# Hybrid decoder block: the bfloat16 copy of the rnn's convolved input on VectorE in place of ScalarE

**Trace summary.** How to read it: one execution, slowest core, us unless ns; L and a number is a source line. 1 busy time by engine, 2 the same in 40 slices (tenths; PEclk the granted TensorE clock), 3 DMA queues, 4 the chain that set the end, 5 groups by cost and what they waited for, 6 DMA issues and landing times.

```text
span 1583.8 us, 25170 instructions; the slowest of 8 cores (1575.6 to 1583.8 us)
## 1 busy us (share of the span) xinstructions
PE 1504.0 (95%) x6848; PEld 671.8 (42%) x6848; DVE 1146.2 (72%) x1726; ACT 894.4 (56%) x1455; POOL 85.9 (5%) x299
## 2 busy tenths in 40 slices
PE   5877998999999999999999999999999999998996
PEld 2323443444444444444444444444444444443442
DVE  4886897558994689847996489956898479955435
ACT  4983883249842687338852488425974378523212
POOL 1110110000100000000000000000000000000000
PEclk9988998999999999999999999999999999999998
DMA  9997999656699853447435474345634454423641
GB/s 180 266 196 198 230 216 205 158 180 221 155 227 226 256 195 128 172 158 242 145 129 180 141 232 150 132 172 202 210 128 164 150 190 143 153 83 132 204 146 68
DMA packets 44345, 279.56 MB, mean 177 GB/s; under 512 B 5040, under 2 KB 5040, under 8 KB 17840
## 3 DMA queue, kind: packets, MB, share of 16 engines
q1 hardware_dynamic: 39168, 242.30, 45.4%
q0 software_dynamic: 5040, 35.65, 14.4%
HBM read 269.54 MB, written 44.04 MB: 198 GB/s over the span
## 4 chain that ended last, share of the span: by engine, by line
PE 71%; DVE 10%; issue 8%; ACT 6%; DMA 4%; DVEq 1%; ACTq 0%; SPq 0%; POOL 0%; POOLq 0%
PE bank L694 43%; PE bank L640 18%; PE bank L668 8%; ACT s_rg L700 2%; DMA s_x<-x 2%; DVE s_ybf L829 2%; DMA s_mring<-wf 1%; DVE s_rt L829 1%; DVE s_acc L829 1%; DVE s_x L970 1%; ACT s_z L700 1%; DVE s_rg L890 1%; DMA s_mring<-ws 1%; PE bank L650 1%; PE bank L649 1%
## 5 line engine op out<-in xcount | busy, mean ns | idle before, releaser
L694 PE MATMUL bank<-s_hTb,s_fring 128*128 128x512 bf16 x2048 | 462.6, 380 | 3.0 <-DVE s_rt L829 3.0
L694 PE MATMUL bank<-s_z,s_fring 128*128 128x512 bf16 x2048 | 458.1, 381 | 4.5 <-ACT s_z L700 4.5
L640 PE MATMUL bank<-s_hTa,s_mring 128*128 128x512 bf16 x1664 | 388.1, 382 | 17.2 <-DVE s_hTa L829 12.6
L700 ACT ACTIVATE s_z<-s_rt 128x512 bf16<-128x512 f32 x256 | 158.7, 627 | 272.5 <-DVE s_rt L829 272.4
L694 PEld LDWEIGHTS bank<-s_z,s_fring 128*128 128x128 bf16 x2048 | 201.3, 98 | 249.2 <-issue 10.9
L694 PEld LDWEIGHTS bank<-s_hTb,s_fring 128*128 128x128 bf16 x2048 | 200.4, 98 | 246.3 <-issue 6.5
L970 DVE TENSOR_TENSOR s_x<-bank,s_x 128x512 f32<-128x512 f32 x256 | 174.6, 686 | 123.7 <-PE bank L694 122.9
L640 PEld LDWEIGHTS bank<-s_hTa,s_mring 128*128 128x128 bf16 x1664 | 163.2, 98 | 220.1 <-issue 28.6
L829 DVE SCALAR_TENSOR_TENSOR s_rt<-bank,s_nB 128x512 f32<-128x512 f32 x256 | 174.6, 687 | 85.3 <-PE bank L694 82.0
L700 ACT ACTIVATE s_rg<-s_rg 128x1024 f32<-128x1024 f32 (+1 forms) x240 | 171.6, 735 | 34.8 <-DVE s_rg L829 31.4
L700 ACT ACTIVATE s_sq<-s_x 128x512 f32<-128x512 f32 x154 | 94.2, 626 | 164.8 <-DVE s_x L950 87.9
(11 more groups left out here) (101 smaller groups left out, 1110.5 us busy)
## 6 DMA issues: line engine op xcount, KB each, us to landing
s_fring<-ws SPq DMA_DIRECT2D x104, 1024.0 KB, 5.9
s_mring<-ws SPq DMA_DIRECT2D x47, 1024.0 KB, 6.4
s_fring<-wf POOLq DMA_DIRECT2D x28, 1024.0 KB, 14.8
s_mring<-ws SPq DMA_DIRECT2D x28, 768.0 KB, 4.8
ws<-s_fring SPq DMA_DIRECT2D x20, 1024.0 KB, 15.4
s_x<-x SPq DMA_DIRECT2D x32, 512.0 KB, 9.3
y<-s_x SPq DMA_DIRECT2D x32, 512.0 KB, 4.8
s_mring<-wf POOLq DMA_DIRECT2D x3, 1024.0 KB, 20.6
```

The lines of the kernel that those rows point to most:

```text
L640: mm = e.matmul(bank_of(c, pos)[:], lhsT=wv[:, k, k0:k0 + 128], rhs=hTa[:, k, :], start=(k == 0), stop=(k == 7))
L694: mm = e.matmul(bank[:], lhsT=wv[:, k, f0:f0 + 128], rhs=rhs, start=(k == 0), stop=(k == 7))
L700: return e.activation(out=out, in_=in_, func=func, **kw)
```

**Starting point.**

| what | value |
|---|---|
| time, median of 3 | 1589.98 us |
| profiled execution, its time | 1585.29 us |
| its span, slowest core | 1583.8 us |
| PE / DVE / ACT / POOL busy | 1504.0 / 1146.2 / 894.4 / 85.9 us |
| granted TensorE clock, cores | 0.983 to 0.986 |

**Reference program.**

```python
def causal_dwconv(x, w):
    k_len = w.shape[0]
    s = x.shape[1]
    xp = jnp.pad(x, ((0, 0), (k_len - 1, 0), (0, 0)))
    y = w[0] * xp[:, 0:s]
    for k in range(1, k_len):
        y = y + w[k] * xp[:, k:k + s]
    return y

def rg_lru(x, w_a, b_a, w_x, b_x, lam):
    r = jax.nn.sigmoid(block_diag_linear(x, w_a, b_a).astype(jnp.float32))
    i = jax.nn.sigmoid(block_diag_linear(x, w_x, b_x).astype(jnp.float32))
    log_a = -LRU_C * r * jax.nn.softplus(-lam.astype(jnp.float32))
    a = jnp.exp(log_a)
    mult = jnp.sqrt(-jnp.expm1(2.0 * log_a))
    bx = mult * (i * x.astype(jnp.float32))
    ...
    _, h = lax.associative_scan(combine, (a, bx), axis=1)
    return h.astype(x.dtype)

def reference(...):
        h = rmsnorm(x, norm_mix_g[l])
        u = jnp.einsum('bsd,dc->bsc', h, w_in[l])
        gate_b, gate_c, v, x_r, g = jnp.split(u, split_pts, axis=-1)
        y_conv = gate_b * causal_dwconv(gate_c * v, conv_w[l])
        xr = causal_dwconv(x_r, rnn_conv_w[l]) + rnn_conv_b[l]
        y_rnn = rg_lru(xr, w_a[l], b_a[l], w_x[l], b_x[l], lru_lambda[l])
        y_rnn = y_rnn * jax.nn.gelu(g)
        y = jnp.concatenate([rmsnorm(y_conv, g_norm_conv[l]),
                             rmsnorm(y_rnn, g_norm_rnn[l])], axis=-1)
        x = x + jnp.einsum('bsc,cd->bsd', y, w_out[l])
        h = rmsnorm(x, norm_mlp_g[l])
        z = jnp.square(jax.nn.relu(jnp.einsum('bsd,df->bsf', h, w_mlp_in[l])))
        x = x + jnp.einsum('bsf,fd->bsd', z, w_mlp_out[l])
    return rmsnorm(x, final_norm_g)
```

**Patch.** The step `xrb` moves from ScalarE's program to VectorE's, for all 64 tiles, at the same place in the list of steps. Its two waits stay (for the third tap of its tile, and for the matmuls that read the buffer two tiles before), and TensorE waits for VectorE's semaphore in place of ScalarE's.

```diff
@@ tensor
                     elif kind == "bd":
                         J = 8 * c + i
-                        e.wait_ge(a_xrb, J + 1)
+                        e.wait_ge(v_xrb, J + 1)
@@ scalar
-                    elif kind == "xrb":
-                        e.wait_ge(v_tap, 3 * J + 3)
-                        if J >= 2:
-                            e.wait_ge(p_bd, J - 1)
-                        act(xrb[i % 2][:], acc_of(c, i), AF.Copy).then_inc(a_xrb, 1)
@@ vector
+                    elif kind == "xrb":
+                        e.wait_ge(v_tap, 3 * J + 3)
+                        if J >= 2:
+                            e.wait_ge(p_bd, J - 1)
+                        e.tensor_copy(out=xrb[i % 2][:], in_=acc_of(c, i)).then_inc(v_xrb, 1)
```

More of the change, by code:

```diff
@@ L436, in build @@
         a_rs = {k: sem("a_rs" + k) for k in "ABFRC"}
-        a_gel, a_xh, a_tap, a_xrb = sem("a_gel"), sem("a_xh"), sem("a_tap"), sem("a_xrb")
+        a_gel, a_xh, a_tap = sem("a_gel"), sem("a_xh"), sem("a_tap")
         a_ex, a_l1, a_rr, a_aa, a_l2, a_e3 = (sem("a_" + k) for k in ("ex", "l1", "rr", "aa", "l2", "e3"))
@@ L442, in build @@
         v_sqA = sem("v_sqA")
-        v_gel, v_y = sem("v_gel"), sem("v_y")
+        v_gel, v_y, v_xrb = sem("v_gel"), sem("v_y"), sem("v_xrb")
         v_cv, v_ct, v_cy, v_ysR, v_ysC = (sem("v_" + k) for k in ("cv", "ct", "cy", "ysR", "ysC"))
```

**Predicted.** The prediction took TensorE to set the pace from chunk 2 on, with chunk 0's chain a separate stage. From 1590.0 us it took 3.5 off in chunk 0 and added 1.0 in steady chunks: 1587.5 us, range 1582 to 1594.

**After the run.** New time over old: 1.0065, so slower.

The kernel takes 1599.65 us, the median of 5 runs (1598.3 to 1601.42), against 1589.98 us before. The ratio is 1.0065, with a 95% interval of 1.005 to 1.008: it became slower by 9.7 us. The forecast was 1587.5 us, with a range of 1582 to 1594. In some executions, of most kernels here, the cores of one die show a lower granted clock and the time is longer (once 1844 us for the kernel before, with one die at 0.83 in place of 0.98), so all times and ratios are those of the other executions.

The account below looks back on a forecast made before the run.

Parts of the forecast that it names:

- TensorE sets the pace from chunk 2 on: Steady mixer part from chunk 2: TensorE busy 95.49 of 96 us, so a faster helper gives back at most half a microsecond.
- a steady VectorE at 81 of 96 us has room: Steady chunks: VectorE can take the added copies, put at 3 to 4 us per chunk.
- at tile 2, behind the taps of tile 3: Steady chunks: tile 2's copy queues 2.3 us behind three taps, costing 0.15 us per chunk, 1 us in all.
- The estimate of 0.35 to 0.48 us: Time of one copy on VectorE, estimated from a 512-column scalar multiply (0.48 us) and a 1024-column cast (0.69 us).
- The 3.5 us expected there: Chunk 0: 3.5 us off, from shed ScalarE work and part of the 5.2 us of TensorE waits for the copy.
- counting work shed by ScalarE as time: Chunk 0: ScalarE sheds 5.0 us and VectorE takes 3.4 us, both about equally loaded, counted towards the gain.
- the 10.0 us for the squares: First 143 us: TensorE was said to wait 10.0 us for the squares at the end of chunk 0.
- such a gain reaches the end of the kernel nearly one to one: A shorter chain in chunk 0 shortens the whole kernel nearly equally, since nothing behind it has slack to swallow it.
- The strongest case against the forecast: TensorE waits 1 us in each of seven chunks, chunk 0 gains nothing: about 1597 us; slower by over 0.2% had chance 0.21.

**Why the prediction was wrong.**

- **What bounds the kernel.** The prediction said that TensorE sets the pace from chunk 2 on, with half a microsecond of idle time in 96 us, and this was right. It follows that relief of ScalarE is worth nothing there, and that a new wait of TensorE costs its full length. The second half was given too little weight: a steady chunk went from 185.7 to 187.0 us.

- **The main cause.** The slowdown of 9.7 us comes from moving a step that TensorE waits for, with 0.42 us of work, into the order of VectorE, where it queues behind the convolution taps and the scan. TensorE stood 0.70 us ahead of the gate matmul of tile 1 and 0.53 us ahead of that of tile 6 in each of chunks 2 to 7, both zero before. In chunk 1 it stood 0.71, 1.22 and 2.27 us at tiles 1, 4 and 5, against 0, 0 and 0.42 us before. With the copies of these tiles back on ScalarE, 15 of 64, the kernel took 1591.5 us, ratio 1.0014 (1.0004 to 1.0024), against 1.0065 (1.005 to 1.008) with all 64 on VectorE. With all 64 on VectorE and only these 15 placed a few instructions earlier, it took 1595.4 us, ratio 1.0037 (1.0022 to 1.0052). So of the 0.65% about 0.3 points are the place of these 15 copies, and what is left is VectorE's added load: an extra copy of every tile that nobody reads, added on VectorE to the kernel before, cost 0.37% by itself. In a steady chunk the same runs took 187.0 us, 186.5 us with the late copies placed earlier and 186.3 us with the unread copy, against 185.7 us before: 0.5 us for the place, and 0.6 us for the load where it was measured alone. In the changed kernel the load's part does not show as a wait of its own: TensorE's added waits stand ahead of the gate matmuls, and the wait for the gated mixer's product, also VectorE's work, is 0.5 us in a steady chunk as before. Once the late copies stand earlier, that wait is 1.3 us.

- **Room on VectorE.** The step "a steady VectorE at 81 of 96 us has room" failed. The extra copy on VectorE that nobody reads, with ScalarE still making the real one, slowed the kernel to 1593.4 us, ratio 1.0037 (1.001 to 1.0064), and a steady chunk by 0.6 us. Idle time of 15 us in 96 does not lie where the copies are: around tiles 1 and 6 of chunk 5 VectorE is busy 20.2 of 21.5 us in the changed kernel (core 0), and TensorE waits for what comes at the end of such a run. The Trainium skill (Perfetto Trace Analysis, Optimizing Scalar/DVE Operations) says that offloading some work to Scalar may make sense if DVE is saturated. The change goes the opposite way, and the trace agrees: taking 15 copies back to ScalarE brought the changed kernel from 1599.65 to 1591.5 us, with the addition that VectorE was saturated in stretches and not by its share.

- **Which tile and how much.** The prediction named the queue as a cost, but at tile 2, behind the taps of tile 3, and put it at 0.15 us per chunk, 1 us in all. At tile 2 the wait measured 0.05 us. It was tiles 1 and 6, behind the other mixer's taps and behind an earlier tile's product and scan, with 1.28 us per chunk in sum. That term was mis-sized by a factor of eight. The planned times hinted at tile 1: the other mixer's taps stand at 15.60, the copy at 16.24 and the gate matmul at 17.75, and those taps take 2.1 us of VectorE in the trace. The Trainium skill (PSUM — Partial Sum Buffer, Engine vs sequencer instructions) says that VectorE's queue is "strict FIFO"; the trace agrees, since the copy started 3.7 us after its input was ready and directly after the taps ahead of it.

- **The size of one copy.** The estimate of 0.35 to 0.48 us was right: 0.42 us. The Trainium skill (VectorE: DVE Perf Modes, The TRN2 errata and The perf-mode tier table) gives a fixed part of about 150 cycles at 0.96 GHz and a doubled rate for a copy out of fp32 in SBUF, so by it a copy of 512 columns is an estimate of (150 + 256) / 0.96 = 423 ns; the measured 417 ns agree.

- **The gain in chunk 0.** The 3.5 us expected there did not come: from the first gate matmul to the output projection of chunk 0 the medians of the 8 cores are 95.7 us before and 95.6 us after. TensorE's waits ahead of the gate matmuls of tiles 5 and 7 fell by 0.93 and 0.75 us and that of tile 6 rose by 1.81 us. The step that failed is counting work shed by ScalarE as time, although VectorE carried nearly as much (97.21 us beside 98.12) and stands in the same chain. The kernel with the unread extra copy, where ScalarE is not relieved, has 96.5 us for the same stretch, but its cores lie up to 2.4 us apart in it, so what the added copies took and the relief of ScalarE gave back in chunk 0 is not shown. The prediction also misread a wait: the 10.0 us for the squares, which it put at the end of chunk 0, stand at the kernel's start, ahead of the first matmul at 9.65 us, out of the change's reach. Since no run shortened chunk 0 by more than its cores vary, the step that such a gain reaches the end of the kernel nearly one to one stayed untested.

- **The other side.** The strongest case against the forecast, TensorE waiting 1 us in each of seven chunks and chunk 0 gaining nothing, for about 1597 us, is close to what happened. What it left out is in chunk 1: waits of 0.71, 1.22 and 2.27 us, and on six of the eight cores a lower clock after the last of them.

**What to carry to other kernels.**

Before a step moves to another engine, look at what stands directly ahead of it in that engine's order at each place, and at how soon its reader comes; an engine at 85% by its share can have no slack at the one place that counts. With TensorE 99% busy, relief of ScalarE brought nothing here, and the step that moved onto VectorE cost in two ways, by its own lateness and by that of what comes behind it. The second was hidden behind the first: with the late copies put earlier, 0.8 us of the 1.3 us that a steady chunk had lost were lost at another wait. If a step has to move, move the instances with slack: with the 15 late copies left on ScalarE the other 49 cost 0.14% on VectorE, and all 64 cost 0.65%. Earlier is not better without limit: with every copy directly behind the last tap of its tile the kernel was the slowest of all, 1604.65 and 1609.5 us, though there VectorE also stood idle for 0.18 us ahead of nearly every copy, until that tap was done.

**What the runs showed of the hardware.**

A short wait can cost more than its length, and it does not do so on every core. In chunk 1 of the changed kernel TensorE stood 2.27 us ahead of tile 5's gate matmul on all 8 cores. On six of them the matmuls soon after started 0.43 us apart in place of 0.22, seven or eight in a row; on cores 2 and 7 they kept to 0.22. The granted clock over 5 us behind the wait was 0.66 on core 3, where the level of 1.2 GHz fills a part of the stretch, and 1.00, the level of 2.4 GHz throughout, on core 2. First core 3, then core 2, both after:

```profile
217.00:222.00 5.00, 4.39 (x13) 1.73 (x14) 3.76 (x7) 3.46 (x6) 0.42 (x2) 0.66 0.74 180
```

```profile
212.00:217.00 5.00, 4.39 (x21) 2.06 (x22) 3.79 (x8) 3.47 (x6) 0.42 (x2) 1.00 0.56 90
```

On core 3 eight such matmuls add 8 x 0.21 = 1.7 us to the wait of 2.3 us. The kernel before shows the same at another place: late in chunk 1's mixer TensorE stands 2.17 us ahead of a sum for a norm on all 8 cores, and the clock falls behind it on cores 0 and 6 alone. What decides between the cores is not shown. The waits of 0.5 to 0.7 us in chunks 2 to 7 left the clock at 1.00 and cost only their length, so the waits in chunk 1 were the dearer ones, by length and on most cores by the clock.

On VectorE a copy directly behind the tap that makes its input started 0.18 us after it (11.0 us of idle time in 60 waits), and the same copy with other work in between lost 0.2 us over the whole run. The scan stood back 0.17 us behind its product in the same way, while the taps, each of which reads the result of the one ahead of it, show next to no idle time between them (0.5 us over 186 of them in the kernel before).
